# A two-layer decoder step on one core: router logits in column quarters, new states in row quarters, the first gather in column halves

## The chip, the cores and the metric

The kernel runs on one core of a Trainium2 chip. The metric is the device time of one execution in microseconds (us). The kernel is written by hand as one instruction program per engine (TensorE, VectorE, ScalarE, GpSimd, and SyncE, which issues most DMAs); each program runs in its own order, and semaphores tie them together.

## The reference, cut to what matters

One inference step of a decoder with two layers, model width D = 1024, on 512 prompt tokens and 64 sample tokens (8 sequences of 8), in float32. Each layer does:

```
h = rmsnorm(x) @ W_in              # u | q | k | v | g, each 512 wide
x = x + [pool_mix(u) | retention(q, k, v) * silu(g)] @ W_out
hf = rmsnorm(x)
group  = top-1 of hf @ w_rg (4 groups);  experts = top-2 of the 4 experts of that group
x = x + sum over the 2 experts: gate * (silu(hf @ w_gate[e]) * (hf @ w_up[e])) @ w_down[e]
# retention, per head of 128 (4 heads), state S is 128 x 128 for each sequence:
S_new = S * gamma^C + (k * k_decay)^T v     # returned for the prompt and for each sample sequence
```

There are 16 experts of inner width 256. The 20 router logits (4 groups and 16 experts) of a token are one 1024-long product with each column. The new retention states of the 8 sample sequences are outputs and are not used again in the step. A final rmsnorm ends it.

## The kernel before, in words

**Tiling.** The 576 tokens stand in five tiles of 128 rows; the last (LAST) holds the 64 sample tokens. The transposed activations have eight blocks of 128 along D (KC = 8). Large products of float32 are made of three fast ones: the weight is split into a high part (ScalarE, `w_hi` L1127 and `gu_hi` L1158) and a low part (VectorE, `w_lo` L2163 and `gu_lo` L2172), the rows likewise, and TensorE adds high x high, low x high and high x low. A matmul of plain float32 is two instructions on TensorE in the trace; a transpose is one.

**Order of a layer.** W_in with pool mixer and retention, W_out, routing, sixteen experts, then the expert outputs are added to x row by row. Layer 1 begins at about 399 us and repeats the order. Nothing plans this order at run time: each engine's program is written out in it, and the calls below stand in one function per engine.

**The logits.** The last quarter of W_out (`wout_mm`, L497 to L501) runs tile by tile. Between the matmuls of tile t stand the logits of tile t - 2 (`logits`, L1664): for each of the eight blocks, the tile's 128 activations are the stationary side and the 20 router columns (`wr`) stream. `ffn_rows` (L1452) then transposes tile t - 1 into PSUM, ScalarE (L1069) and VectorE (L2102) copy the two halves to `xT`, and the logits read `xT`. The logits of tiles 3 and LAST follow at the end, with `idle_turns` between them: matmuls on constants (`still`, L1469) whose results nobody reads.

**Routing.** VectorE (L1970 to L2024) takes the picks from the logits; TensorE counts positions in each expert (`pos_mm`) and builds the tables of row indices with twenty 32-column matmuls (L1890, L1891); VectorE turns these into `rowidx`; GpSimd's `gather` (L901) fetches up to 128 rows of an expert from DRAM (`xn_d`) with one indirect DMA each, into `hg[e % 3]`. ScalarE computes the exponentials of the gates (L1362), which need one table of functions, and then loads the one that holds Silu (`table`, L1028).

**The experts.** For expert e TensorE transposes the gathered rows (`rows_t`, L1481), ScalarE (`rows_hi`, L1178 and L1181) and VectorE write their high and low parts (`hgTh`, `hgTl`), TensorE multiplies by the gate and up weights (`expert`, L1543 to L1547 and L1473 to L1475), ScalarE and VectorE form the activation, TensorE multiplies by the down weights, and GpSimd scatters the result to `y_d` (L910). While expert 0 is multiplied, its successor's rows are transposed, and ScalarE casts the successor's weights.

**New sample states.** S * gamma is put into PSUM by a product of an identity and the old state (`late_old`, L1748), the new part is added on top (`late_new`, L1753: decayed keys as the stationary side, 128 rows of them, against `vb`, in which GpSimd has laid v out in eight blocks, one for each sequence, and zeroed the rows of the other sequences). ScalarE copies the result out (`late_state`, L1086) and SyncE stores it. Heads 2 and 3 do this around the table matmuls, in four steps (head, half of the sequences); heads 0 and 1 do it at the end of the layer from a copy of keys and values in DRAM (`end_state`, L1762 and L1765; the mask is ScalarE's `end_mask`, L1192), followed by four idle turns. The order around the tables in TensorE's program is:

```
late_new(L, 2, 0)                        # L1882, behind the positions
...                                      # table matmuls, tab_mm
for h, n in LATE_STEPS[1:]:              # L1893
    late_old(L, h, n); late_new(L, h, n)
idle_turns(3, 1)
pe.wait_ge(gat[0], 16 * used(L, 0, 0)); rows_t(0, t_mm, pair=True)
```

**Start.** TensorE runs eleven idle turns as soon as VectorE has cleared `still` (L2226); VectorE clears the empty rows of x right after (L2228).

## Time and profile before

| what | value |
|---|---|
| median of 3 runs | 815.85 us (815.0, 815.85, 815.87) |
| the profiled execution | 814.6 us, its span 812.8 us |
| mean granted TensorE clock | 0.994 of full speed |
| TensorE busy | 799.0 us, 98% of the span |
| VectorE busy | 599.8 us, 74% |
| ScalarE busy | 476.3 us, 59% |
| GpSimd busy | 326.3 us, 40% |

The span runs from the first to the last instruction; the execution's own time is 1.8 us longer. Busy times are sums over the engine's instructions, and the matmuls of TensorE overlap in the pipeline, so that one row's duration (0.39 us for a 512-column instruction) is longer than the distance to the next (0.23). In the timeline a bracket gives the idle time in front of a row and what ended it. All times in rows are microseconds from the start of the span.

### The profile page before, as it was taken

To read this page: it belongs to the slowest core of one execution; us is meant where nothing else is said; L and a number is where in the kernel's file an instruction comes from. 1 tells how busy PE (TensorE), PEld (TensorE's weight loads), DVE (VectorE), ACT (ScalarE), POOL (GpSimd) and SP (SyncE) were. 2 spreads that over 40 slices of the span, in tenths; PEclk is the share of its full clock that TensorE was granted. 3 is DMA by queue.
4 is the path that set the end of the run, shared out by engine and by line. 5 is a ranking of instruction groups with operands and counts; after the bars stand their busy time and mean duration, and the time that the engine had idled before them with its cause. 6 is when DMAs were issued, how large, how long until landed. Compare 5 with 4: busy or idle time off the path is not lost.

```text
span 812.8 us, 11902 instructions
## 1 busy us (share of the span) xinstructions
PE 799.0 (98%) x4078; PEld 638.9 (79%) x4078; DVE 599.8 (74%) x950; ACT 476.3 (59%) x808; POOL 326.3 (40%) x225
## 2 busy tenths in 40 slices
PE   9999999999999999999999999999999999999996
PEld 6887788878868888888588887888788678888861
DVE  5444646574789999999754456647757899999986
ACT  5633342622479888887663432443334798888874
POOL 0016995410042245664100199915001333665530
PEclk9999999999999999999999999999999999999998
DMA  8832223325939999998853222231387599999967
GB/s 294 290 113 66 77 78 105 105 79 191 412 137 379 369 365 384 395 371 292 275 175 118 74 79 76 55 98 71 105 325 305 202 417 367 383 381 392 335 237 290
DMA packets 57295, 188.18 MB, mean 232 GB/s; under 512 B 10862, under 2 KB 11886, under 8 KB 49036
## 3 DMA queue, kind: packets, MB, share of 16 engines
q1 hardware_dynamic: 44476, 156.57, 53.5%
q0 software_dynamic: 10368, 23.09, 7.7%
q10 hardware_dynamic: 2400, 7.87, 2.5%
q8 instruction: 29, 0.48, 0.2%
q14 instruction: 22, 0.18, 0.1%
HBM read 173.00 MB, written 29.39 MB: 249 GB/s over the span
## 4 chain that ended last, share of the span: by engine, by line
PE 88%; DVE 5%; DMA 3%; issue 1%; ACT 1%; SPq 0%; POOL 0%; ACTq 0%; POOLq 0%; DVEq 0%
PE ps L497 13%; PE ps L1473 12%; PE ps L1475 12%; PE ps L1474 11%; PE ps L501 10%; PE ps L500 10%; PE ps L1481 3%; PE ps L499 3%; PE ps L1672 2%; PE ps L1452 2%; DMA back<-y_d 2%; DMA hg<-xn_d,rowidx 1%; PE ps L1697 1%; PE ps L1712 1%; PE ps L1423 1%
## 5 line engine op out<-in xcount | busy, mean ns | idle before, releaser
L497 PE MATMUL ps<-wh,hT 128*128 128x512 f32 x408 | 163.5, 401 | 0.2
L910 POOL DMA_INDIRECT y_d<-y,rowidx x32 | 112.7, 3521 | 125.7 <-DVE y L2197 117.9
L2172 DVE TENSOR_TENSOR gul<-wgu,eh 128x1024 fp32r<-128x1024 f32 x128 | 150.1, 1211 | 0.3 <-ACT eh L1158 0.3
L2163 DVE SCALAR_TENSOR_TENSOR wl<-raw,gcol,wh 128x512 fp32r<-128x512 f32 x80 | 76.7, 961 | 77.2 <-ACT wh L1127 77.1
L1158 ACT ACTIVATE eh<-wgu 128x1024 fp32r<-128x1024 f32 x128 | 128.5, 1058 | 4.5 <-PE ps L1475 3.6
L501 PE MATMUL ps<-wh,lT 128*128 128x512 f32 x313 | 122.3, 391 | 0.0
L500 PE MATMUL ps<-wl,hT 128*128 128x512 f32 x313 | 121.9, 389 | 0.0
L1473 PE MATMUL ps<-eh,hgTh 128*128 128x512 f32 x240 | 96.6, 403 | 0.4 <-issue 0.4
L1475 PE MATMUL ps<-eh,hgTl 128*128 128x512 f32 x240 | 93.9, 391 | 0.0
L1474 PE MATMUL ps<-gul,hgTh 128*128 128x512 f32 x240 | 93.5, 390 | 0.0
L1127 ACT ACTIVATE wh<-raw,gcol 128x512 fp32r<-128x512 f32 x80 | 57.3, 719 | 59.6 <-PE ps L499 56.1
L497 PEld LDWEIGHTS ps<-wh,hT 128*128 128x128 f32 x408 | 76.7, 188 | 15.5 <-issue 0.9
L2177 DVE TENSOR_TENSOR dnl<-wdn,eh 128x1024 fp32r<-128x1024 f32 x64 | 75.2, 1209 | 2.1 <-ACT eh L1171 2.0
L501 PEld LDWEIGHTS ps<-wh,lT 128*128 128x128 f32 x313 | 58.7, 188 | 12.9
L500 PEld LDWEIGHTS ps<-wl,hT 128*128 128x128 f32 x313 | 59.0, 188 | 10.9
L1171 ACT ACTIVATE eh<-wdn 128x1024 fp32r<-128x1024 f32 x64 | 64.5, 1062 | 0.0
L886 POOL TENSOR_TENSOR winA<-uT 128x719 f32<-128x719 f32 x8 | 11.9, 1493 | 110.5 <-ACT uT L1233 110.3
L901 POOL DMA_INDIRECT hg<-xn_d,rowidx x32 | 38.1, 1189 | 43.7 <-PE ps L1481 35.1
L1475 PEld LDWEIGHTS ps<-eh,hgTl 128*128 128x128 f32 x240 | 45.0, 188 | 9.9
L1473 PEld LDWEIGHTS ps<-eh,hgTh 128*128 128x128 f32 x240 | 45.1, 188 | 9.2 <-issue 0.8
L1474 PEld LDWEIGHTS ps<-gul,hgTh 128*128 128x128 f32 x240 | 45.2, 188 | 8.4
L1473 PE MATMUL ps<-eh,actTh 128*128 128x512 f32 x120 | 49.9, 416 | 0.0
(271 smaller groups left out, 1630.6 us busy)
## 6 DMA issues: line engine op xcount, KB each, us to landing
wgu<-in_gate_up SPq DMA_DIRECT2D x64, 1024.0 KB, 12.6
wdn<-in_w_down SPq DMA_DIRECT2D x64, 512.0 KB, 12.1
raw<-in_w_in SPq DMA_DIRECT2D x79, 256.0 KB, 2.7
raw<-in_w_out SPq DMA_DIRECT2D x32, 256.0 KB, 2.8
back<-y_d SPq DMA_DIRECT2D x16, 512.0 KB, 5.9
s<-in_state_ret POOLq DMA_DIRECT2D x8, 512.0 KB, 4.2
xn_d<-xf ACTq DMA_DIRECT2D x8, 512.0 KB, 6.5
x_in<-in_x_cols SPq DMA_DIRECT2D x8, 288.0 KB, 5.2
```

Of the source, the lines that this page charges most:

```text
L497: pe.matmul(out, both, w_h, start=first, stop=False)
L500: pe.matmul(out, both, w_l, start=False, stop=False)
L501: return pe.matmul(out, l[:, t * P:(t + 1) * P], w_h, start=False, stop=final)
L910: pool.indirect_dma_start(out=y_d, out_offset=bass.IndirectOffsetOnAxis(ap=rowidx[:, 1, e:e + 1], axis=0), in_=y[s][:, :], in_offset=None, ...
L1158: sc.activation(gu_split(e, p)[:, :], gu_pair(wgu, wgu3, e, s, p), ACT.Copy).then_inc(ghi, 1)
L1171: sc.activation(dn_split(e, k)[:, :], dn_chunk(wdn, wdn3, e, s, k), ACT.Copy).then_inc(dhi, 1)
L1473: pe.matmul(out, hi_l, hi_r, start=first, stop=False)
L1474: pe.matmul(out, hi_l, lo_r, start=False, stop=False)
L1475: return pe.matmul(out, lo_l, hi_r, start=False, stop=final)
L2163: ve.scalar_tensor_tensor(out=wl[S % SPL][:, :], in0=raw[S % RAW][:, :], scalar=gcol[:, 0, L, s % KC:s % KC + 1], in1=wh[S % SPL][:, :].bi ...
L2172: ve.tensor_tensor(gu_pair(gul, gul3, e, s, p), gu_pair(wgu, wgu3, e, s, p), gu_split(e, p)[:, :].bitcast(F32), ALU.subtract).then_inc(glo, 1)
L2177: ve.tensor_tensor(dn_chunk(dnl, dnl3, e, s, k), dn_chunk(wdn, wdn3, e, s, k), dn_split(e, k)[:, :].bitcast(F32), ALU.subtract).then_inc(d ...
```

## The change

It does five things, in both layers.

1. **Logits of tiles 0 to 2.** The router columns become the stationary side, padded to 32 columns, and the tile's activations stream. The eight blocks of D go to four column quarters of one PSUM bank (`quarter_logits`), two blocks on top of each other in each. ScalarE copies the bank's 128 columns to `lgq` (`logits_out`), and one matmul with a table of ones, `quarters`, adds the four quarters and turns them back to tokens by columns (`sum_logits`). Both stand after W_out's matmuls of the tile, with `ffn_rows` between them. Tiles 3 and LAST stay as they were; one idle turn is added ahead of `ffn_rows(L, LAST)`.
2. **New states.** Keys and values of two heads are packed in the 128 rows: each quarter of 32 rows holds four sequences of one head. Four matmuls, each with one row quarter as both sides and each into a bank of its own, take the place of four with all rows (`new_states`). The masked values are four blocks wide, not eight. `late_old` of the second and third step moves ahead of the tables, the last and the new parts stand behind them. At the layer's end the same is done for heads 0 and 1 (`end_states`), with `end_mask` once for both heads and 16 idle turns where there were four.
3. **First gather.** VectorE writes indices of half rows (`halfidx`) ahead of `rowidx`; GpSimd gathers the left 512 columns of expert 0's rows and then the right ones. TensorE transposes the left half, multiplies blocks k = 0 and 1, then waits for the right half, transposes it, and goes on.
4. **ScalarE and VectorE behind the tables.** ScalarE does one late state before the exponentials and three after the rows of expert 0, and loads the Silu table after these. VectorE makes two of the three low parts of expert 0's first weights ahead of its wait for the exponentials.
5. **Start.** TensorE's idle turns wait for `ready0`, which VectorE signals when x's empty rows are cleared, and no longer for `still` alone.

```diff
--- before.py
+++ after.py
...
-        "turn": np.broadcast_to(np.arange(NT, dtype=f) * P, (P, 2 * NT, NT)),
+        "turn": np.broadcast_to(np.arange(NT, dtype=f) * P, (P, NT)),
+        "quarters": p[:, None] % 32 == np.arange(20)[None],
...
-        wr = tile("wr", [P, KC, 20])
+        wr_padded = tile("wr", [P, KC * 20 + 12])
+        wr = wr_padded[:, 0:KC * 20].rearrange("p (k n) -> p k n", k=KC)
...
+        lgq = tile("lgq", [P, 3, P], off=region + 28 * 1024)
...
-                sp.wait_ge(vb_done, NH * L + NH - LATE)
+                sp.wait_ge(vb_done, 2 * L + 1)
...
-                    sp.wait_ge(s_late, 4 * L + (4, 3)[j])
+                    sp.wait_ge(s_late, 4 * L + (4, 2)[j])
...
+            def gather_half(e, half, sem):
+
+                cols = slice(512 * half, 512 * half + 512)
+                pool.indirect_dma_start(out=hg[e % 3][:, cols], out_offset=None, in_=xn_d.rearrange("r (h d) -> (r h) d", h=2),
+                                        in_offset=bass.IndirectOffsetOnAxis(ap=halfidx[:, half:half + 1], axis=0),
+                                        bounds_check=half_bound, oob_is_err=False).then_inc(sem, 16)
...
                 for h in range(LATE, NH):
-                    if h == 2:
-                        pool.wait_ge(sg_done, NT * (L + 1))
-                        pool.wait_ge(o_mm, NT * L + LAST)
-                    if h == 3:
-                        pool.wait_ge(on_tr, NT * L + 5)
-                    pool.tensor_tensor(vb[h][:, :, :], over(zq(LAST, "v")[:, h * P:(h + 1) * P], DECB),
-                                       c("seqm").unsqueeze(2).to_broadcast([P, DECB, P]), ALU.mult).then_inc(vb_done, 1)
+                    last = pool.tensor_tensor(v_late[NSAMP * (h - LATE):NSAMP * (h - LATE) + NSAMP, :, :],
+                                              over(zq(LAST, "v")[0:NSAMP, h * P:(h + 1) * P], 4), seqm[0:NSAMP], ALU.mult)
+                    if h < NH - 1:
+                        link(last)
+                last.then_inc(vb_done, 1)
+                pool.wait_ge(vb_done, 2 * L + 1)
...
-                pool.wait_ge(tidx_done, L + 1)
-                for e in range(3):
+                pool.wait_ge(tidx_done, 2 * L + 1)
+                gather_half(0, 0, gat_left)
+                gather_half(0, 1, gat[0])
+                pool.wait_ge(tidx_done, 2 * L + 2)
+                for e in (1, 2):
...
+            def logits_out(L, t):
+
+                sc.wait_ge(lgq_mm, 3 * L + t + 1)
+                sc.activation(lgq[:, t, :], ps[7][:, t * P:(t + 1) * P], ACT.Copy).then_inc(lgq_out, 1)
...
-            def end_mask(L, h):
+            def end_mask(L):
 
                 sc.wait_ge(gain_ld, end_loads(L))
-                for b in range(DECB):
-                    last = sc.activation(vb[h][0:NSAMP, b, :], kv_end[0:NSAMP, LATE + h, :], ACT.Copy, scale=c("seqm")[0:NSAMP, b:b + 1])
+                for b in range(4):
+                    last = sc.activation(v_end[:, b, :], kv_end[:, 1, :], ACT.Copy, scale=c("seqm")[:, b:b + 1])
                 last.then_inc(vb_done, 1)
...
+                    if t >= 2:
+                        logits_out(L, t - 2)
...
+                logits_out(L, 2)
...
-                late_state(L, 2, 0)
                 late_state(L, 3, 0)
                 sc.wait_ge(most_done, L + 1)
                 sc.activation(gex[:, :, :], gds[:, :, :], ACT.Exp).then_inc(exp_out, 1)
                 sc.activation(small[:, 6:8, :], small[:, 4:6, :], ACT.Exp).then_inc(exp_out, 1)
 
-                table(ACT.Silu)
-                late_state(L, 3, 1)
-                late_state(L, 2, 1)
                 sc.wait_ge(xn_st, 16 * NT * (L + 1))
                 rows_hi(L, 0)
+                late_state(L, 3, 1)
+                late_state(L, 2, 0)
+                late_state(L, 2, 1)
+                table(ACT.Silu)
                 gu_hi(L, 1, 1, 0, range(2))
...
-            def rows_t(s, sem, pair=False):
-                for half in range(2):
+            def rows_t(s, sem, pair=False, halves=range(2)):
+                for half in halves:
...
+                        pe.wait_ge(gat[0], 16 * used(L, 0, 0))
+                        rows_t(0, t_mm, halves=(1,))
                         pe.wait_ge(hg_hi, rows_split(L, e, 0))
...
+            def quarter_logits(L, t):
+
+                if t == 0:
+                    pe.wait_ge(wlo, W_STEPS * L + WIN_STEPS + 12)
+                    pe.wait_ge(xw, 15 * L + 2 * NT + 2)
+                pe.wait_ge(hi_done, ffn_hi_done(L) + t + 1)
+                pe.wait_ge(lo_done, ffn_lo_done(L) + t + 1)
+                for k in range(KC):
+                    q = 32 * (k % 4)
+                    last = pe.matmul(ps[7][q:q + 32, t * P:(t + 1) * P], wr_padded[:, 20 * k:20 * k + 32], xT[:, k, t * P:(t + 1) * P],
+                                     start=(k < 4), stop=(k >= 4))
+                last.then_inc(lgq_mm, 1)
+
+            def sum_logits(L, t):
+
+                pe.wait_ge(lgq_out, 3 * L + t + 1)
+                last = pe.matmul(ps[0][:, 20 * t:20 * t + 20], lgq[:, t, :], c("quarters"), start=True, stop=True)
+                if t == 2:
                     last.then_inc(lg_mm, 1)
...
-            def late_new(L, h, n):
-
-                pe.wait_ge(vb_done, NH * L + h - LATE + 1)
-                pe.matmul(ps[B_LATE[h - LATE][n]][:, :], kd_late[:, h - LATE, :], vb[h][:, 4 * n:4 * n + 4, :],
-                          start=False, stop=True).then_inc(skv_mm, 1)
-
-            def end_state(L, h):
+            def new_states(banks, keys, values, first):
+
+                for h in range(2):
+                    for n in range(2):
+                        rows = slice(NSAMP * h + 32 * n, NSAMP * h + 32 * n + 32)
+                        last = pe.matmul(ps[banks[h][n]][:, :], keys[rows, :], values[rows, :, :], start=first, stop=True)
+                last.then_inc(skv_mm, 1)
+
+            def end_states(L):
 
                 pe.wait_ge(gain_ld, end_loads(L))
                 old = L + 1 < NL
                 if old:
-                    for n in range(2):
-                        pe.matmul(ps[B_END[L][h][n]][:, :], ident, s0_end[h][:, 4 * n:4 * n + 4, :], start=True, stop=False)
-                pe.wait_ge(vb_done, NH * L + NH - LATE + h + 1)
-                for n in range(2):
-                    last = pe.matmul(ps[B_END[L][h][n]][:, :], kv_end[0:NSAMP, h, :], vb[h][0:NSAMP, 4 * n:4 * n + 4, :], start=not old, stop=True)
-                last.then_inc(skv_mm, 1)
+                    for h in range(LATE):
+                        for n in range(2):
+                            pe.matmul(ps[B_END[L][h][n]][:, :], ident, s0_end[h][:, 4 * n:4 * n + 4, :], start=True, stop=False)
+                pe.wait_ge(vb_done, 2 * L + 2)
+                new_states(B_END[L], kv_end[:, 0, :], v_end, not old)
...
-            pe.wait_ge(still_set, 1)
+            pe.wait_ge(ready0, 4)
             idle_turns(7, 11)
...
-                    if t >= 2:
-                        logits(L, t - 2, range(0, 4))
                     wout_mm(L, 2 * KC - 2, t)
                     wout_mm(L, 2 * KC - 1, t)
-                    if t in (2, 3):
-                        logits(L, t - 2, range(4, KC))
+                    if t >= 2:
+                        quarter_logits(L, t - 2)
                     if t:
                         ffn_rows(L, t - 1)
-                logits(L, 2, range(4, KC))
-                idle_turns(3, 1)
+                    if t >= 2:
+                        sum_logits(L, t - 2)
+                idle_turns(3, 2)
...
-                late_new(L, 2, 0)
+                late_old(L, *LATE_STEPS[1])
+                late_old(L, *LATE_STEPS[2])
...
-                for h, n in LATE_STEPS[1:]:
-                    late_old(L, h, n)
-                    late_new(L, h, n)
+                late_old(L, *LATE_STEPS[3])
+                pe.wait_ge(vb_done, 2 * L + 1)
+                new_states(B_LATE, kd_late, v_late, False)
                 idle_turns(3, 1)
 
-                pe.wait_ge(gat[0], 16 * used(L, 0, 0))
-                rows_t(0, t_mm, pair=True)
+                pe.wait_ge(gat_left, 16 * (L + 1))
+                rows_t(0, t_mm, pair=True, halves=(0,))
...
-                    end_state(L, 0)
-                    end_state(L, 1)
-                    idle_turns(0, 4)
-            end_state(NL - 1, 0)
+                    end_states(L)
+                    idle_turns(0, 16)
+            end_states(NL - 1)
             own_rows(3)
-            end_state(NL - 1, 1)
             own_rows(LAST)
...
+            for half in range(2):
+                last = ve.tensor_scalar(halfidx[:, half:half + 1], ps[2][:, 0:1], 2.0, 2.0 * NO_ROW + half, ALU.mult, ALU.add)
+            last.then_inc(tidx_done, 1)
...
+            gu_lo(L, 0, 0, range(2))
...
-            gu_lo(L, 0, 0, range(3))
+            gu_lo(L, 0, 0, (2,))
```

## Rows read from the trace of the kernel before

**Rows 1.** The page, the chain that ended last: shares of the span by engine.
```profile
PE 88%; DVE 5%; DMA 3%; issue 1%; ACT 1%; SPq 0%; POOL 0%; ACTq 0%; POOLq 0%; DVEq 0%
```

**Rows 2.** Timeline, TensorE, layer 0: start, us, operation [idle, releaser].
```profile
231.79 0.18 PE L1890 MATMUL ps<-name_p,slot_of 128*128 128x32 bf16 x1 [0.89 <-DVE slot_of L2000]
...
238.22 1.09 PE L1481 MATMUL ps<-cst,hg 128*128 128x128 f32 x8 [0.32 <-DMA hg<-xn_d,rowidx]
239.20 0.50 PE L1543 MATMUL ps<-eh,hgTh 128*128 128x512 f32 x1
...
245.66 0.40 PE L1543 MATMUL ps<-eh,hgTh 128*128 128x512 f32 x1
```

**Rows 3.** Timeline, ScalarE, the same stretch.
```profile
235.78 1.28 ACT L1028 ACT_TABLE_LOAD   x1
...
237.18 0.58 ACT L1086 ACTIVATE s_out<-ps 128x512 f32<-128x512 f32 x1
...
239.85 2.00 ACT L1158 ACTIVATE eh<-wgu 128x1024 fp32r<-128x1024 f32 x2
243.67 1.06 ACT L1158 ACTIVATE eh<-wgu 128x1024 fp32r<-128x1024 f32 x1 [1.82 <-PE ps L1475]
244.64 0.58 ACT L1181 ACTIVATE hgTh<-ps 128x512 fp32r<-128x512 f32 x1
```

**Rows 4.** The chain in order of time, last quarter of W_out: start, us, what.
```profile
209.69 0.80 PE ps L1672 x8
210.49 0.33 PE ps L497
210.82 0.23 PE ps L500
...
212.75 0.92 PE ps L1452 x8
```

**Rows 5.** The chain in order of time, sample heads in column quarters.
```profile
168.76 0.87 PE ps L1742 x32
```

**Rows 6.** Timeline, VectorE and ScalarE, the copies of two tiles to xT.
```profile
210.62 0.68 DVE L2102 COPY xT<-ps 128x512 f32<-128x512 f32 x1
...
213.27 0.60 ACT L1069 ACTIVATE xT<-ps 128x512 f32<-128x512 f32 x1 [1.48 <-PE ps L1452]
```

**Rows 7.** Timeline, ScalarE: the nearest 128-column work, two in 0.68.
```profile
793.70 0.68 ACT L1098 ACTIVATE gdiag<-cst,pgate 128x128 f32<-128x128 f32 x2
```

**Rows 8.** Timeline, TensorE and VectorE, the end of layer 0.
```profile
390.28 1.96 PE L1762 MATMUL ps<-s_end,cst 128*128 128x512 f32 x4 [0.23 <-issue]
...
397.85 2.61 DVE L2288 SCALAR_TENSOR_TENSOR x<-back,pgate,back 128x512 f32<-128x512 f32 x3 [1.09 <-DMA back<-y_d]
```

**Rows 9.** Windows: us, busy PE, PEld, DVE, ACT, POOL; then PEclk, DMA, GB/s.
```profile
626.50:627.00 0.50, 0.50 (x1) 0.11 (x1) 0.47 (x2) 0.22 (x1) 0.50 (x1) 0.50 0.00 0
804.50:805.00 0.50, 0.26 (x1) 0.00 (x0) 0.50 (x1) 0.25 (x1) 0.00 (x0) 1.00 1.00 410
807.00:807.50 0.50, 0.00 (x0) 0.00 (x0) 0.50 (x1) 0.47 (x3) 0.00 (x0) 0.69 1.02 418
```

**Rows 10.** Timeline, GpSimd, the first two gathers of layer 0.
```profile
233.68 1.11 POOL L901 DMA_INDIRECT hg<-xn_d,rowidx  x1 [1.58 <-DVE rowidx L2006]
235.10 0.99 POOL L901 DMA_INDIRECT hg<-xn_d,rowidx  x1 [0.30 <-issue]
```

**Rows 11.** DMA issues: count, KB each, median us from issue to landing.
```profile
raw<-in_w_in SPq DMA_DIRECT2D x79, 256.0 KB, 2.7
...
kv_d<-z SPq DMA_DIRECT2D x2, 64.0 KB, 2.2
```

**Rows 12.** The page, costliest groups: busy us, mean ns, then idle before.
```profile
L2172 DVE TENSOR_TENSOR gul<-wgu,eh 128x1024 fp32r<-128x1024 f32 x128 | 150.1, 1211 | 0.3 <-ACT eh L1158 0.3
```

**Rows 13.** Timeline, TensorE and VectorE, the start.
```profile
1.01 4.53 PE L1469 MATMUL ps<-still 128*128 128x512 bf16 x11 [1.01 <-DVE still L2226]
...
1.23 0.91 DVE L2228 MEMSET x<- 64x1024 f32 x1 [0.27 <-issue]
```

More of the change, by code:

```diff
@@ L203, in build @@
         rowidx = tile("rowidx", [P, 2, NE], U32)
+        halfidx = tile("halfidx", [P, 2], U32)
         tab = region + 4096 * 3
@@ L310, in build @@
         on = [heads_tile(f"on{t}", d_at + 2048 * t if t < LAST else r12 + 10 * 1024) for t in range(NT)]
-        vb = [tile(f"vb{i}", [P, DECB, P], off=(d_at, d_at + 4096, gn_at, d_at + 4096)[i]) for i in range(NH)]
+        v_end = tile("v_end", [P, 4, P], off=d_at)
+        v_late = tile("v_late", [P, 4, P], off=gn_at + 2048)
         gu3_at, dn3_at = (s0_at[0], d_at), (gn_at, region + 4096 * 8)
@@ L335, in build @@
         gu3_ld = [sem(f"gu3_ld{h}") for h in range(2)]; dn3_ld = [sem(f"dn3_ld{k}") for k in range(2)]
-        gat = [sem(f"gat{i}") for i in range(3)]
+        gat = [sem(f"gat{i}") for i in range(3)]; gat_left = sem("gat_left")
         early_ld = [sem("early_ld0"), sem("early_ld1")]
@@ L1083, in late_state @@
             def late_state(L, h, n):
-                sc.wait_ge(skv_mm, 6 * L + LATE_STEPS.index((h, n)) + 1)
+                sc.wait_ge(skv_mm, 2 * L + 1)
                 sc.activation(s_out[h - LATE][:, 4 * n:4 * n + 4, :], ps[B_LATE[h - LATE][n]][:, :].rearrange("p (b e) -> p b e", b=4),
@@ L1256, in key_decay @@
                     sc.wait_ge(kv_mm, LAST * L + t - 1)
+                n = tokens(t)
                 for h in range(NH):
-                    dst = kd_late[:, h - LATE, :] if t == LAST and h >= LATE else kd[t % 2][:, h, :]
-                    last = sc.activation(dst, zq(t, "k")[:, h * P:(h + 1) * P], ACT.Copy,
-                                         scale=c("kdec", 1 + NL)[:, 1 + L if t == LAST else 0, h:h + 1])
+                    late = t == LAST and h >= LATE
+                    dst = kd_late[NSAMP * (h - LATE):NSAMP * (h - LATE) + NSAMP, :] if late else kd[t % 2][0:n, h, :]
+                    last = sc.activation(dst, zq(t, "k")[0:n, h * P:(h + 1) * P], ACT.Copy,
+                                         scale=c("kdec", 1 + NL)[0:n, 1 + L if t == LAST else 0, h:h + 1])
                 last.then_inc(kd_done, 1)
@@ L1664, in logits @@
             def logits(L, t, ks=range(KC)):
-                out = ps[0][:, 20 * t:20 * t + 20] if t < 3 else ps[1][:, 0:20] if t == 3 else ps[7][0:NSAMP, 0:20]
-                pe.wait_ge(wlo, W_STEPS * L + WIN_STEPS + 12)
+                out = ps[1][:, 0:20] if t == 3 else ps[7][0:NSAMP, 0:20]
                 pe.wait_ge(hi_done, ffn_hi_done(L) + t + 1)
@@ L1672, in logits @@
                     last = pe.matmul(out, xT[:, k, t * P:t * P + tokens(t)], wr[:, k, :], start=(k == 0), stop=(k == KC - 1))
-                if t >= 2 and ks[-1] == KC - 1:
+                if ks[-1] == KC - 1:
+                    last.then_inc(lg_mm, 1)
+            def quarter_logits(L, t):
[13 more added lines that the diff above has]
+                if t == 2:
                     last.then_inc(lg_mm, 1)
@@ L2033, in later_turns @@
                                   c("pair", 2 * NT).unsqueeze(3).to_broadcast([P, 2 * NT, 2, NE]), ALU.mult))
-            link(ve.tensor_tensor(reached[:, :, :], place_of[:, :].unsqueeze(2).to_broadcast([P, 2 * NT, NT]), c("turn", 2 * NT), ALU.is_ge))
+            link(ve.tensor_tensor(reached[:, :, :], place_of[:, :].unsqueeze(2).to_broadcast([P, 2 * NT, NT]), over(c("turn"), 2 * NT), ALU.is_ge))
             link(ve.tensor_reduce(turn1[:, :], reached[:, :, :], AX.X, ALU.add))
@@ L2224, in expert @@
                     early_sum(L, 1)
-            ve.memset(still[:, :], 0.0).then_inc(still_set, 1)
+            ve.memset(still[:, :], 0.0)
+            ve.memset(wr_padded[:, KC * 20:KC * 20 + 12], 0.0)
             ve.memset(msq[:, LAST:NT], 1.0)
```

37 lines of the change are left out of this document (19 added, 18 removed).

## The prediction, before the changed kernel was run

> **What bounds the kernel now.** I read the page's chain of waits first: nearly nine tenths of the span are TensorE's own work [rows 1], so outside a few places every microsecond that TensorE stands still or works longer goes straight into the time. Then I read the chain and the timelines of the four places that the change touches in layer 0 (and the same places in layer 1, about 398.6 us later): the last quarter of W_out with the logits (207 to 228 us), the routing and the first gather (228 to 246 us), the layer's end (389 to 400 us), and the start. The reader is to see which engine has slack in each. In the logits stretch TensorE has none. In the first expert TensorE waits for the gather, then runs on without a gap, and ScalarE beside it is idle for 1.82 us [rows 2, 3]. The experts after that repeat in a dense TensorE rhythm, so a delay at expert 1 is not given back.
>
> In these rows a plain float32 matmul of the code is two instructions ("x8" is four matmuls), a transpose is one.
>
> **Logits by column quarters (per layer).** Before, a tile of logits is two blocks of 0.80 us [rows 4], 1.60 us. After, it is 16 instructions with 32 columns of weights. The trace has that form: 32 such instructions for the four column quarters take 0.87 us [rows 5], so 16 take 0.44. The sum by the "quarters" table is two instructions with full weights, 0.10 each by the 0.80 for eight: 0.20. TensorE is spared 0.96 per tile, 2.9 for three tiles; one more idle turn (as long as one 512-column matmul, 0.23 [rows 4]) leaves 2.7.
>
> Against it stand waits that were not there, because TensorE's queue is in order. quarter_logits(0) now waits for VectorE's copy of the tile's second half, which ends at 211.30 [rows 6], while the twelve W_out matmuls, without the block of logits between them (0.80 and 0.10 for the restart after it), are done at about 211.05 [rows 4]: 0.3. And sum_logits stands right behind eight transposes of 0.92 [rows 4]. ScalarE must first take those (its copy starts 0.52 after the chain's transposes and lasts 0.60 [rows 4, 6]) and then make the new 128x128 copy, 0.34 by its nearest row [rows 7]. 0.52 + 0.60 + 0.34 is 1.46, so TensorE waits nearly 0.6 at each of three tiles. Behind that wait stand W_out's matmuls of the next tile. Sum of waits 0.3 + 3 x 0.6 = 2.1; net gain 0.6, of which I take **0.4 per layer**, since two more blocks per tile pay their restart. Bounds: 2.7 gained if nothing waits; nothing if each of the six blocks pays the 0.10 of a restart (0.33 against 0.23 [rows 4]).
>
> **Late states around the tables.** Two matmuls of old states now stand between the positions and the table matmuls, where one new state stood: 0.97 more (1.96 for two [rows 8]). In layer 0 TensorE idled 0.89 there [rows 2]; in layer 1 the granted clock is at its lower level (0.50, that is 1.2 GHz) just then and nothing is left over [rows 9]. So 0 to 0.5 of delay per layer; I take 0.2 for both together.
>
> **First rows by halves.** The two index operations take the place of the two that stood there, so GpSimd starts the left half when it started the whole, at 233.68 [rows 10]. A gather still has 128 indices and I keep GpSimd's 1.0 us for it; the right half starts 1.42 later [rows 10], lands near 239.2, and experts 1 and 2 follow one start later, which TensorE asks for only when most of expert 0 is done. The whole landed 4.5 after its start [rows 2, 10]. Half the bytes: 72 rows of 4 KB on average (576 tokens, two experts of 16 each) are 295 KB; loads of 256 and 64 KB land in 2.7 and 2.2 [rows 11], so 148 KB less are worth 0.4: left half at 237.8. Bounds: nothing (238.2), and 1.0 of GpSimd plus the smallest transfer's 2.2 (236.9). I take 237.8, since it scales between measured sizes.
>
> From there TensorE's first matmul comes 0.98 after its first transpose [rows 2]: 238.8. Four matmuls (k = 0, 1) take 1.0: 239.8. Only then, in queue order, come the four right transposes, 0.45: 240.25, and ScalarE has them at 240.45. Behind these rows ScalarE now has three late states and the Silu table, which it did before the rows until now. Its queue: right rows 0.5, three states at 0.5 [rows 3], table and its warming 1.40 (235.78 to 237.18), three weight casts at 1.0 (2.00 for two), expert 1's left rows 0.58: 6.9 in all, ending at 247.3. Before, these left rows were ready at 245.2 (244.64 + 0.58), and expert 1's first matmul ran at 245.66 without waiting. It now waits for 247.3: **1.65 late**. VectorE adds to it: expert 1's third subtraction (1.21 [rows 12]) can start only after ScalarE's third cast at 246.7 and its own second subtraction, then the product of expert 0 and the low rows follow, ready at 249.5, where TensorE, eight matmuls (1.95) after 247.3, would have asked at 249.25. With that 0.25, **1.9 per layer**. The chain that comes next (expert 0's activations, down weights, expert 1) starts from that transpose and moves with it. Bounds: 1.0 if the left half lands at 236.9, 2.3 if at 238.2.
>
> The gain of VectorE's reordering (two subtractions ahead of the wait for the exponentials) I cost at nothing: VectorE had them ready before TensorE asked, and ScalarE's rows hide it.
>
> The rule to weigh is the table's. The Trainium skill (ScalarE: Activation LUTs, What ACT_TABLE_LOAD costs) counts a drain of 1.38 us beside a load of 1.28, 2.66 us for a switch; by that ScalarE's queue would be 1.26 longer and the whole sum 2.5 larger. The trace has 1.40 from the load to the next work, and the row decides.
>
> **GpSimd, SyncE.** The masks of v shrink to half the rows and half the blocks; GpSimd idles there. The late stores now leave some 3 us later, and with them the loads of expert 3, which ScalarE asks for only in expert 2; I cost that at nothing, and up to 1 us if the weight stream has no such slack.
>
> **The layer's end.** Eight state matmuls, 0.97 each [rows 8], become four and a group of four in row quarters, and 4 idle turns become 16. No row shows row quarters. Column quarters run four at once [rows 5], so the group takes 0.97 as the lower bound and 3.9 (one by one) as the upper; I take the lower, since the form of the column quarters is nearest. 2.9 less and 12 turns of 0.22 more is 0.3 less; VectorE's first sum of the next layer starts at 397.85 on a DMA and takes half a tile of its 2.61 for three halves [rows 8], so TensorE can start at 398.55 at best, and 0.2 of the 0.3 is left. Once: **-0.2**, or +2.6 without the overlap.
>
> The Trainium skill (TensorE: Matmul & The Clock Gate, Measured speedup vs the span model) states 3.07 times for four row tiles of 512 columns; by that the group would be 1.26 and this term +0.1. No run here shows it yet.
>
> **Start.** TensorE's first idle turns wait for VectorE's clearing of x, done at 2.14 instead of 1.0 [rows 13]. The eleven took 4.53, 0.41 each, mostly at the lower clock. If the clock rises where it did, they end 0.15 after the first real matmul could start; if not, 1.2. I take 0.15.
>
> **At the kernel's end** the chain goes through the last scatter, the row loads and VectorE; the shorter masks on ScalarE leave it as it is: 0.
>
> **Sum.** 2 x (-0.4) + 0.2 + 2 x 1.9 - 0.2 + 0.15 = **+3.15 us**. The profiled execution took 814.6 us (span 812.8 and 1.8 around it) and would become 817.75. The median of the runs is 815.85, 1.25 above it; I put the difference on the median: **819.0 us**.
>
> **Rivals.**
> - *The clock falls ahead of expert 0.* TensorE's late states end at about 234.6 now (tables from 231.79 [rows 2] in twenty short instructions of 0.03, then 0.97 + 0.97 + 0.22), so it idles some 3.2 us before the left half; before, state matmuls filled this gap. At the end of the run it fell about 2.4 us after the last matmul (TensorE is busy for 0.26 of the window from 804.50, and the clock is at 0.69 in the one from 807.00 [rows 9]). At the lower level left transposes, four matmuls and right transposes take 1.5 us more, all ahead of ScalarE's queue: 3.0 for both layers, **822.0**. Against it: a fall that comes later costs less, since ScalarE is the bound by then.
> - *The left half lands at 236.9*, GpSimd's descriptors being cheaper for 2 KB rows: 0.9 per layer less, **817.2**. Against it: two starts stand 1.42 apart whatever they move.
> - *The packed logits pay in full* (the other side): if ScalarE's copies come early enough that TensorE never waits in the last quarter of W_out, 2.1 per layer come back, **814.8**. It outweighs the expert's delay once the waits stay under 0.5 per layer. For it: ScalarE is idle more than half of this stretch. Against it: the copy waits for the transposes in front of it in ScalarE's queue.
> - *Row quarters run one by one*: 2.8 more at the layer's end, **821.8**.
>
> **Chances.** Forecast 0.46, clock 0.17, early half 0.15, logits in full 0.14, row quarters 0.08. A difference under 0.2% (1.6 us) can't be told from none here. Slower takes the forecast, the clock, the row quarters and a rest of the early half, less some of the forecast's own spread (817.2 to 820.6): 0.67. Within: most of the early half and half of the logits, 0.20. Faster: 0.13, where full logits and an early half meet. The range from 814.7 to 822.2 leaves out the better half of the logits case and the worst of the clock.
>
> **What would show it.** Right: in the changed kernel's timeline TensorE idles about 1.6 us ahead of expert 1's first matmul, released by ScalarE's copy of its rows, and ScalarE is busy without a gap from the right half on; about 0.6 idle ahead of each sum_logits, released by ScalarE. The 16 quarter instructions show about 0.44. Wrong: expert 1 starts without a wait, or the left half lands over 1 us before the whole did, or the stretch from 207 to the last logits shrinks by over 2 us. The granted clock between the tables and expert 0 tells the second rival.

## The result, and the profile after

The changed kernel took 822.4 us at the median of 4 runs (820.9 to 823.43), the kernel before 815.42 beside it: 1.0076 times as long, with an interval from 1.0042 to 1.011. In a second set of runs, on another chip, it was 823.7 us against 815.54: 1.0097, from 1.0075 to 1.0119. So it is slower by 6 to 8 us, where 3.15 were forecast; the forecast range ended at 822.2, and the two medians lie 0.2 and 1.5 above that.

The page of the changed kernel, span and shares of the chain that ended last, answers [rows 1]:
```profile
span 820.1 us, 11935 instructions
...
PE 85%; DVE 5%; DMA 4%; ACT 4%; issue 2%; POOL 0%; ACTq 0%; POOLq 0%; DVEq 0%
```
ScalarE was 1% of the chain and is 4%, TensorE fell by 3. Where that happens is read from TensorE's timeline, layer 0, the rows that answer [rows 2]:
```profile
238.73 0.65 PE L1506 MATMUL ps<-cst,hg 128*128 128x128 f32 x4 [2.24 <-DMA hg<-xn_d,halfidx]
239.70 0.79 PE L1570 MATMUL ps<-eh,hgTh 128*128 128x512 f32 x1 [0.32 <-ACT hgTh L1199]
...
241.57 1.06 PE L1506 MATMUL ps<-cst,hg 128*128 128x128 f32 x4
...
249.62 0.50 PE L1570 MATMUL ps<-eh,hgTh 128*128 128x512 f32 x1 [1.38 <-DVE gul L2221]
```
Three things are to be seen. TensorE idles 2.24 us ahead of the left half, where it idled 0.32 ahead of the whole. The left half's four matmuls and the right half's transposes are long (0.79 where it was 0.50). And expert 1 starts at 249.62, not 245.66, behind a wait of 1.38. ScalarE's timeline, which answers [rows 3], has the reason for that wait:
```profile
242.66 0.60 ACT L1202 ACTIVATE hgTh<-ps 128x512 fp32r<-128x512 f32 x1 [2.74 <-PE ps L1506]
243.16 0.59 ACT L1107 ACTIVATE s_out<-ps 128x512 f32<-128x512 f32 x1
243.63 1.09 ACT L1107 ACTIVATE s<-ps 128x512 f32<-128x512 f32 x2
244.75 1.28 ACT L1044 ACT_TABLE_LOAD   x1
...
246.15 2.94 ACT L1179 ACTIVATE eh<-wgu 128x1024 fp32r<-128x1024 f32 x3
248.99 0.57 ACT L1202 ACTIVATE hgTh<-ps 128x512 fp32r<-128x512 f32 x1
```
Right rows, three states, table, three casts, expert 1's rows, without a gap: 242.66 to 249.56 is 6.9 us, and expert 1's first matmul follows at 249.62. The bracket on that matmul names VectorE, because a subtraction ended at nearly the same moment. But the matmul asks only for the first of three subtractions (L1569), and by VectorE's row that one was done at about 248.4:
```profile
247.23 3.50 DVE L2221 TENSOR_TENSOR gul<-wgu,eh 128x1024 fp32r<-128x1024 f32 x3 [2.11 <-ACT eh L1179]
```
So ScalarE's copy released it. In layer 1 TensorE's timeline says so itself:
```profile
650.42 0.50 PE L1570 MATMUL ps<-eh,hgTh 128*128 128x512 f32 x1 [0.48 <-ACT hgTh L1202]
```
And the windows of the same stretch (the first number behind the busy times is the granted clock) have the reason for the long matmuls, the lower level, 1.2 GHz:
```profile
239.00:240.00 1.00, 0.68 (x5) 0.45 (x4) 0.97 (x2) 0.66 (x2) 0.70 (x2) 0.67 0.22 74
240.00:241.00 1.00, 1.00 (x3) 0.81 (x3) 1.00 (x3) 0.00 (x0) 1.00 (x1) 0.50 0.54 94
...
243.00:244.00 1.00, 1.00 (x6) 0.79 (x6) 0.71 (x2) 1.00 (x3) 0.89 (x1) 1.00 0.44 172
```
The logits stretch, TensorE's timeline (before: [rows 4]):
```profile
212.88 0.64 PE L1711 MATMUL ps<-xT,wr 128*32 128x128 f32 x16 [0.41 <-DVE xT L2151]
213.45 1.09 PE L1477 MATMUL ps<-cst,x 128*128 128x128 f32 x8
214.96 0.40 PE L1718 MATMUL ps<-cst,lgq 128*128 128x20 f32 x2 [0.42 <-ACT lgq L1090]
215.21 0.48 PE L501 MATMUL ps<-wh,hT 128*128 128x512 f32 x1
```
The three forecast waits for ScalarE are there in each layer, and so is the wait for VectorE's copy (0.41, where 0.3 was forecast).

The next table takes both traces apart at the same landmarks of TensorE's timeline: how much longer than in the profile of the kernel before each stretch took, in us (two numbers: layer 0 and layer 1). The last column is a second profile of the kernel before, from the experiments.

| stretch | forecast | changed | changed again | before again |
|---|---|---|---|---|
| start to W_out's last quarter | +0.15 | +1.43 | +0.52 | +0.48 |
| that quarter with the logits | -0.4, -0.4 | +0.27, +0.24 | +0.33, +0.29 | +0.03, 0.00 |
| to the table matmuls | +0.1, +0.1 | -0.01, -0.58 | 0.00, -0.57 | +0.64, -0.58 |
| to the first rows' transposes | -0.4, -0.4 | -1.18, -0.94 | -1.19, -0.93 | -0.15, +0.14 |
| to expert 0's activations | +2.3, +2.3 | +3.79, +3.07 | +3.76, +3.79 | -0.03, +0.01 |
| experts 1 to 15 | 0, 0 | +0.24, +0.58 | +0.27, -0.48 | +0.52, -0.12 |
| layer 0's end to layer 1 | -0.2 | -0.24 | +0.53 | +0.36 |
| layer 1's front | 0 | +0.08 | +0.18 | +0.30 |
| last expert to the end | 0 | +0.55 | +2.10 | +0.70 |
| sum | +3.15 | +7.30 | +8.60 | +2.30 |

So one stretch, the first expert, is the largest term, as forecast; of the others most are a little worse than forecast and the two ahead of the first rows better; and some vary from one execution to the next by as much as they are worth. The kernel before does that too: its clock fell ahead of the tables in layer 1 in the first profile [rows 9] and in layer 0 in the second, which is why the stretch to the tables shows -0.6 in layer 1 for the changed kernel, and +0.64 and -0.58 for the kernel before again.

### The profile page after: what moved, and what is told of

It is laid out like the page before. It is cut to its first block, busy times and chain, and to the rows that moved or that the text cites. A ratio compares the mean times of both kernels' runs of the same rounds, so it can differ in the third digit from the quotient of the medians.

```text
span 820.1 us, 11935 instructions
## 1 busy us (share of the span) xinstructions
PE 793.5 (97%) x4104; PEld 630.3 (77%) x4104; DVE 597.1 (73%) x955; ACT 469.6 (57%) x790; POOL 322.7 (39%) x227
## 4 chain that ended last, share of the span: by engine, by line
PE 85%; DVE 5%; DMA 4%; ACT 4%; issue 2%; POOL 0%; ACTq 0%; POOLq 0%; DVEq 0%
PE ps L501 12%; PE ps L1498 11%; PE ps L1500 11%; PE ps L1499 11%; PE ps L505 9%; PE ps L504 9%; PE ps L1506 3%; PE ps L503 3%; DMA wgu<-in_gate_up 3%; PE ps L1494 1%; PE ps L1477 1%; PE ps L1743 1%; PE ps L1758 1%; PE ps L1448 1%; DVE x L2013 1%
## 5 line engine op out<-in xcount | busy, mean ns | idle before, releaser
L920 POOL DMA_INDIRECT y_d<-y,rowidx x32 | 108.3, 3385 | 128.9 <-DVE y L2246 128.3
L981 POOL TENSOR_TENSOR xf<-x,gain 64x512 f32<-64x512 f32 x4 | 5.1, 1267 | 114.9 <-ACT xf L1070 114.9
```

What stands on the lines that cost most here:

```text
L920: pool.indirect_dma_start(out=y_d, out_offset=bass.IndirectOffsetOnAxis(ap=rowidx[:, 1, e:e + 1], axis=0), in_=y[s][:, :], in_offset=None, ...
```

## The experiments

All are timed against the kernel before on their own chip; "us less" is against the changed kernel unless said otherwise.

**The changed kernel again.** No edit.

> The changed kernel once more, beside the three below. Both theories: 820 to 823.5 us, as in its four runs. If the run-to-run spread comes from how early the granted clock falls ahead of expert 0, runs with a lower mean clock are the longer ones.

823.7 us (821.49 to 824.4), ratio 1.0097 [1.0075, 1.0119]. The clock falls in the same place. Its five runs have a mean granted clock of 0.988 to 0.992, the nine of the kernel before beside them 0.994 to 0.998; within the five the lower clock isn't the longer run.

**Idle turns ahead of the left half.**
```diff
-                idle_turns(3, 1)
+                idle_turns(3, 10)
                 pe.wait_ge(gat_left, 16 * (L + 1))
```


> Nine more idle turns on TensorE (0.22 us each, 2.0 in all) in the gap of 2.24 us ahead of the left half of the first gather; nothing else is changed. Theory A (the granted clock falls in that gap, its lower level stretches everything up to the right half's transposes, and ScalarE's queue behind the rows starts that much later): the clock stays at its upper level through 238 to 246 us, expert 1's first matmul comes 1.6 to 2 us earlier in layer 0 and 0.9 to 1.5 in layer 1; time 2.5 to 3.5 us less than the changed kernel, and less spread from run to run. Theory B (ScalarE's queue alone sets expert 1, the clock is beside the path): at most 0.5 less.

822.83 us, ratio 1.0085 [1.0062, 1.0107]: not told apart from the changed kernel. TensorE's timeline:
```profile
239.64 0.65 PE L1506 MATMUL ps<-cst,hg 128*128 128x128 f32 x4 [0.39 <-DMA hg<-xn_d,halfidx]
...
249.24 0.50 PE L1570 MATMUL ps<-eh,hgTh 128*128 128x512 f32 x1 [1.54 <-DVE gul L2221]
```
The gap is filled and the clock stays up behind it (1.00 from 240 to 244 us), and from the rows to expert 0's activations it takes 12.73 and 12.74 us (changed: 14.02 and 13.30; before: 10.23 in both). But the wait at expert 1 stays, since ScalarE's queue is as long as in the changed kernel. So expert 1's first matmul comes only 1.3 and 0.6 us earlier, counted from the first transposes, less than theory A expected and, in this place, more than theory B's 0.5. In this profile the clock was at 0.50 from 229 to 232.6 us, ahead of the turns, and the tables came 0.9 later than in the changed kernel.

**ScalarE's old order.** The lines moved:
```diff
-                sc.wait_ge(xn_st, 16 * NT * (L + 1))
-                rows_hi(L, 0)
                 late_state(L, 3, 1)
                 late_state(L, 2, 0)
                 late_state(L, 2, 1)
                 table(ACT.Silu)
+                sc.wait_ge(xn_st, 16 * NT * (L + 1))
+                rows_hi(L, 0)
```


> The changed kernel with ScalarE's three late states and the Silu table put back ahead of the rows of expert 0. Theory A: the 3.0 us fit only in part into ScalarE's 2.2 us of idling, the left rows come 0.6 later, expert 1 then starts without a wait (1.38 and 0.48 us of TensorE idling go); 0.3 to 1.2 us less than the changed kernel over both layers. Theory B: the whole expert delay of 3.8 and 3.1 us shrinks to about 0.6 each: 5 to 6 us less.

821.91 us, ratio 1.0079 [1.0059, 1.0099]; not told apart either. The wait at expert 1 is gone in both layers, and the stretch takes 14.08 and 12.95: nothing won in layer 0. TensorE now waits 0.99 for the left rows, and the windows of this kernel show the lower clock longer, to past 246 us:
```profile
239.00:240.00 1.00, 0.40 (x4) 0.16 (x2) 0.94 (x2) 0.99 (x3) 0.70 (x2) 0.68 0.20 74
243.00:244.00 1.00, 1.00 (x5) 0.81 (x4) 0.02 (x1) 0.65 (x2) 0.41 (x1) 0.50 0.79 213
245.00:246.00 1.00, 1.00 (x4) 0.81 (x3) 1.00 (x2) 0.84 (x1) 0.00 (x0) 0.50 0.62 238
246.00:247.00 1.00, 1.00 (x5) 0.78 (x5) 1.00 (x2) 0.00 (x0) 0.00 (x0) 0.91 0.53 205
```
**Both, and the table between the halves.** The nine turns, and on ScalarE:
```diff
+                late_state(L, 3, 1)
+                late_state(L, 2, 0)
+                late_state(L, 2, 1)
                 sc.wait_ge(xn_st, 16 * NT * (L + 1))
-                rows_hi(L, 0)
-                late_state(L, 3, 1)
-                late_state(L, 2, 0)
-                late_state(L, 2, 1)
+                rows_hi(L, 0, (0,))
                 table(ACT.Silu)
+                rows_hi(L, 0, (1,))
```


> The nine idle turns, and ScalarE's order new: three late states ahead of the left rows (in its 2.2 us of idling), the Silu table between left and right rows, where ScalarE waits for TensorE. Theory A: clock at its upper level, expert 1 without a wait in both layers; from the first transposes to expert 1's first matmul 7.5 to 7.9 us (before 7.44, changed 10.9 and 10.2); 5.5 to 6 us less than the changed kernel, so within 0.2% of the kernel before. Theory B: the same place as with ScalarE's old order alone.

In its place it did nearly what theory A said: expert 1 starts without a wait, 8.10 and 7.94 us behind the first transposes, and expert 0's activations come after 10.93 and 10.75 us, 0.7 and 0.5 more than before. And the time did not move: 824.0 us, ratio 1.01 [1.0076, 1.0124]. The 3 us came back behind it. Experts 3 to 5 took 2.3 us (layer 0) and 2.0 us (layer 1) longer than before. The waits of ScalarE in this kernel from 255 to 300 us (engine, line, what for: us in total, times, longest) name the cause:
```profile
ACT eh L1179 <- DMA wgu<-in_gate_up: 5.5, 4, 2.2
```
It had no such wait before. SyncE's queue in that kernel:
```profile
240.30 1.76 SPq L789 DMA_DIRECT2D out_new_ret_sample<-s  x1
249.10 2.12 SPq L654 DMA_DIRECT2D wgu<-in_gate_up  x2
```
and in the kernel before:
```profile
238.71 0.43 SPq L785 DMA_DIRECT2D out_new_ret_sample<-s  x1
244.21 0.91 SPq L650 DMA_DIRECT2D wgu<-in_gate_up  x2
```
Expert 3's weights are asked for only when the two late states have landed in DRAM, and everything that follows is in the same queue. They now start 4.9 us later: the last store leaves 1.6 later, and takes 8.7 us to land (at 249.03) where it took 5.4. The queue also waits there for the first three gathers, but the last of these had landed at 247.00. In the changed kernel itself the weights started 6.5 later, but expert 1 was late as well and hid most of it:
```profile
250.71 0.81 SPq L654 DMA_DIRECT2D wgu<-in_gate_up  x2
```

**Expert 3's weights ahead of these waits**, added to the kernel above:
```diff
                     sp.dma_start(o["new_ret_sample"][L, LATE + j], s_out[j][:, :, :]).then_inc(late_st, 16)
+                load_gu(L, AHEAD, 0)
...
                 sp.wait_ge(late_st, 64 * (L + 1))
-                load_gu(L, AHEAD, 0)
```


> The kernel with nine idle turns, late states ahead of the rows and the table between the halves, with one more edit: SyncE issues expert 3's gate and up weights behind the two state stores, and no longer waits until these have landed. Theory C (taking away ScalarE's delay had uncovered the weight stream, which started 4.9 us later than before): the waits of experts 2 to 5 (2.3 us of lateness in layer 0, 2.1 in layer 1) shrink to under 0.5 per layer; 3.5 to 5 us less than with the turns and the table alone. If the stream is late for another reason (the transfers themselves are slower), no change within 0.5.

818.29 us, ratio 1.0037 [1.0023, 1.0052]: clear of 1.01 [1.0076, 1.0124], the kernel without this edit. Experts 3 to 5 take 0.03 and 0.02 us longer than before. SyncE's queue in this kernel:
```profile
241.51 1.52 SPq L654 DMA_DIRECT2D wgu<-in_gate_up  x2
```
This settles the second cause: the weight stream behind the late stores, most of whose price the late first expert had hidden.

**The old start.** TensorE waits for `still` alone again.
```diff
...
-            pe.wait_ge(ready0, 4)
+            pe.wait_ge(still_set, 1)
             idle_turns(7, 11)
...
```


> The changed kernel, but TensorE's idle turns at the start wait for still alone, as before. Theory C (the loss is a sum of separate places, and the start is one): the first real matmul comes as before, 5.8 us instead of 6.5, and the stretch to W_out's first transposes is 1.2 us shorter; 1.0 to 1.4 us less than the changed kernel. Theory D (everything ahead of the experts is slack, because the weight stream that starts behind the late stores sets the experts): 0 to 0.3 less.

822.44 us, ratio 1.0093 [1.0079, 1.0107]: not told apart. In the profile the first real matmul came at 5.75 (before 5.78; changed 6.51 and 6.17), yet W_out's last quarter began 0.36 later than before (changed 1.43 and 0.52; the kernel before in its second profile 0.48). So the new start has a price of 0.4 to 0.8 at the first matmul; further on the spread covers all but the 1.43, and the time doesn't show it.

**Sums one tile later.**
```diff
+                    if t >= 3:
+                        sum_logits(L, t - 3)
                     if t >= 2:
                         quarter_logits(L, t - 2)
...
-                    if t >= 2:
-                        sum_logits(L, t - 2)
                 idle_turns(3, 2)
                 ffn_rows(L, LAST)
+                sum_logits(L, 2)
```


> The changed kernel, but TensorE adds up a tile's quarter logits one tile later, when ScalarE's copy has long been made (the last one behind the transposes of LAST). Theory C: the three waits of 0.42 us per layer go, and with them a restart each; from the first to the last transposes of W_out's last quarter 15.2 to 15.5 us instead of 16.6 (before 16.3); 2.0 to 2.8 us less over both layers. Theory D: the waits go, but the time falls by at most 0.5.

In the place: 1.63 and 1.66 us less than before in the two layers, 1.9 less than the changed kernel, so the waits were what ate the gain. In the time: 820.5 us, ratio 1.0064 [1.0034, 1.0095], which overlaps the changed kernel's. In the profile layer 0 gave it back: 1.24 at experts 3 to 5, with 4.5 us of ScalarE's waits for weights, and 1.89 at expert 15, behind VectorE's wait for row loads. The nine runs fall apart by the clock: four with a mean of 0.996, the level of the kernel before, took 816.96 to 818.09 us; four with 0.987 to 0.992 took 822.12 to 828.26; the ninth, with 0.995, took 820.5. The profile is of one of the slower four, so where the clock stayed up in the others isn't seen.

**All together.** Turns, order, early loads, later sums, old start, and twelve idle turns ahead of the last row loads (`idle_turns(B_END[NL - 1][0][0], 16)`, not 4).

> All of these together (idle turns, late states and table, early loads, later sums, old start), and twelve more idle turns ahead of the last row loads, where the clock fell in one of the profiles. Theory C: the places add up, 9 to 11 us less than the changed kernel, so 811 to 814 us, 0.2 to 0.6% faster than before. Theory D: as the early loads alone.

815.84 us, ratio 1.0004 [0.999, 1.0017]: 7 us come back, and the kernel is where the kernel before was, not faster. Theory C's 811 to 814 us were not reached. From W_out's first transposes to expert 0's activations TensorE is 1.1 us ahead of before in layer 0 and 1.5 in layer 1; the layer's end and the kernel's end give it back. The chain at the end of layer 0, in order of time, no longer runs through TensorE:
```profile
376.66 5.65 DMA back<-y_d
382.31 0.03 issue
382.33 1.28 DVE back L2327
383.62 0.34 DVE act L2260
```
The row loads of expert outputs set when VectorE comes to expert 15's activations.

**The same without the gather's idle turns** (`idle_turns(3, 1)` again).

> The kernel with all waits filled, without the nine idle turns ahead of the first gather's left half. What did the clock cost by itself, now that ScalarE's queue is no longer behind the rows? Theory E (the clock): it falls in the gap of 2.2 us, and the transposes and eight matmuls up to about 242 us run at its lower level; 1.2 to 1.8 us per layer, 2.4 to 3.6 us more than with the turns. Theory F (only ScalarE's queue counted): within 0.8.

814.41 us, ratio 0.9993 [0.9983, 1.0003]. In the place theory E was right: 12.31 and 13.30 us against 10.71 and 10.73, so the lower clock costs 1.6 and 2.6 there, as TensorE's timeline of layer 1 shows (0.80 for the first matmul, 1.12 for the transposes):
```profile
633.57 1.12 PE L1507 MATMUL ps<-cst,hg 128*128 128x128 f32 x4 [2.29 <-DMA hg<-xn_d,halfidx]
...
634.79 0.80 PE L1571 MATMUL ps<-eh,hgTh 128*128 128x512 f32 x1
```
In the time it was wrong: no loss against the kernel with the turns. In the profile without turns the clock stays up ahead of the tables, where it fell with them (226.1 to 229.5 us, and the same place in layer 1), which is worth 0.9 per layer; layer 0 from its experts to its end is 1.3 shorter, and the end of the kernel 1.0. Yet within this kernel the time goes with the clock: five runs with a mean of 0.993 or more took 812.64 to 813.86 us, seven with 0.992 or less 813.9 to 815.83. Why the turns win in their place and not in the time isn't settled; the two kernels ran on different chips.

**The whole first gather**, in the kernel with all waits filled, the table ahead of the rows.
```diff
-                gather_half(0, 0, gat_left)
-                gather_half(0, 1, gat[0])
                 pool.wait_ge(tidx_done, 2 * L + 2)
-                for e in (1, 2):
+                for e in range(3):
...
```


> The kernel with all waits filled, but expert 0's rows gathered whole, and the Silu table behind the late states, ahead of the rows. Theory E (the halves pay once nothing stands behind them): the rows come 1.1 us later, the second wait and restart of 0.5 go; 1.0 to 1.6 us more over both layers. Rival: the third start on GpSimd (1.3 us) delays the next gathers and the stores behind them, and so the weight stream; then whole is 0 to 1 us less.

814.53 us, ratio 0.9987 [0.9971, 1.0002]. From the tables to expert 0's activations it takes 16.7 and 16.5 us (16.7 and 16.4 before), 0.7 and 0.5 more than with halves (16.0 in both). So in their place the halves are worth half a microsecond in a layer, as theory E had it, and the time doesn't show it.

**Two of three sums later.** `sum_logits(L, 2)` stands behind `ffn_rows(L, 3)` again.

> The kernel with all waits filled, but the last tile's sum stands behind its own transposes again (one wait of 0.42 per layer); the profile of all_waits_filled had the granted clock at its lower level from 226 to 229 us, right behind a logits stretch without any wait. If the shorter stretch brought that fall, this one has the clock up, and takes 0.5 to 1.5 us less; if not, 0.5 to 1 us more.

815.04 us, ratio 0.9996 [0.9983, 1.0008]. Nothing told apart; the clock falls ahead of the tables in this profile too (227.3 us), and that stretch is 0.9 longer than before. The logits stretch is still 1.3 shorter than before here, so this run alone decides little; but the next one shows the same fall with the old logits.

**The kernel before again.**

> The kernel before once more, for a second profile of it. If the late landing of the last row loads is part of the change, act of the last expert to the end takes 28.5 to 29.0 us as in the first profile; if it varies between executions of any kernel here, it may take 29.3 to 31. The same for the start: W_out's first transposes at 207.2 or up to 0.7 later.

816.85 us, span 815.1. Start 0.48 later, last expert to the end 0.70 longer, and the lower clock from 228.1 to 231.5 us of layer 0, where the first profile had it in layer 1 [rows 9]. So neither the change nor a shorter logits stretch is needed for a fall at that place. In the chain of this profile the last row loads land later than the 6.80 us that the first one had:
```profile
796.42 7.44 DMA back<-y_d
```
The changed kernel's second profile:
```profile
802.08 8.12 DMA back<-y_d
```
So part of the late end is spread. The edited kernels whose chain ends in the same way had 7.7 to 8.6; whether the change adds to it stays open.

## Why the prediction was right in kind and half in size

**First expert.** ScalarE's queue was right row for row: 6.9 us were worked out from the right rows to expert 1's rows, and 6.9 measured in both layers; expert 1 then waits for ScalarE's copy of its rows, as named. The wait is 1.38 and 0.48 us in the first profile and 1.50 and 1.52 in the second, where 1.6 was forecast. VectorE adds to it as named, about 0.13 and not 0.25 (TensorE's product with the low rows starts 0.36 behind the matmul in front of it, where the others stand 0.23 apart). And where idle turns hold the clock and nothing else is changed, the stretch is 2.5 longer than before, and 2.3 was forecast.

Two terms in front of that queue were off. The left half landed 3.35 and 3.41 us after GpSimd's start, not 4.1 (the lower bound was 3.2, the rival of the early half), and the stretch up to it is 0.8 and 0.5 better than forecast. And the clock rival happened. TensorE idled 2.2 us, not 3.2; the granted clock was at 0.50 from 239.3 to 242.7 us in layer 0, beginning 0.6 after TensorE had taken up work again, and from 642.1 to 645.5 in layer 1, beginning 1.9 after. The stretch took 1.5 us more than forecast in layer 0 and 0.8 in layer 1, in the second profile 1.5 in both, which is what the rival had.

That rival's 822.0 us is the time that came nearest, and this is partly luck. The first profile is 4.15 us longer than the forecast: the first expert has 2.3 of it, the start 1.3, the logits 1.3 and smaller terms 1.4, and 2.1 came back ahead of the tables and with the early left half.

The clock and ScalarE's queue hide each other, so the experiments show their worth only together. Later than before from the first transposes to expert 0's activations, us:

| | rows behind ScalarE's queue | rows ahead of it |
|---|---|---|
| clock falls | +3.8, +3.1 | +2.1, +3.1 |
| idle turns hold it | +2.5, +2.5 | +0.7, +0.5 |

(Upper right: the kernel with all waits filled but the turns, whose other edits lie elsewhere; its lower level lasted 3.4 us in layer 0 and 6.8 in layer 1, that of the upper left 3.4 in both.) Neither cure brings more than 1.7 in a layer by itself, both bring 2.6 to 3.1.

**Logits.** This step failed: a gain of 0.4 per layer was forecast, a loss of 0.25 measured. The waits were right (TensorE stands 0.59 at each sum, from the transposes' 0.92 to the sum at 214.96; 0.6 was forecast). The work was mis-sized: the 16 quarter instructions take 0.57 us, not the 0.44 scaled from 32 short ones [rows 5], and the sum 0.25, not 0.20. Over three tiles that is 0.54, the wait for VectorE's copy adds 0.11, and the 0.65 are the whole miss.

**SyncE's queue.** This is the step that was missed furthest, though the changed kernel hardly shows it: the later stores were put at some 3 us later, and costed at nothing and at most 1 us. The last one leaves 6.0 later (244.75, before 238.71), and expert 3's weights start 6.5 later. In layer 0 expert 1 is late as well, and experts 3 to 5 lose 0.02. In layer 1 of the first profile, where expert 1 waits only 0.48, they lose 1.05, and from 655 to 700 us ScalarE waits for weights:
```profile
ACT eh L1179 <- DMA wgu<-in_gate_up: 4.1, 3, 1.6
```
As soon as the first expert is mended, the late stream costs 2.3 and 2.0 us there.

**Late states, layer's end.** The two old states ahead of the tables cost nothing in layer 0 (the sum had 0.1). Row quarters run together, the answer to [rows 8] in TensorE's chain of the changed kernel:
```profile
394.74 3.67 PE ps L1811 x8
398.41 1.07 PE ps L1801 x8
```
1.07 for eight instructions against 3.67 for eight with all rows: the lower bound of 0.97 was nearly right. The whole term was -0.24 where -0.2 was forecast; but the second profile has +0.53 and the kernel before again +0.36, so this near hit lies within the spread. The ratio is 3.4; the Trainium skill (TensorE: Matmul & The Clock Gate, Measured speedup vs the span model) gives 3.07, and the measurement decides here. For the table, 1.40 us stand again from the load at 244.75 to the next work at 246.15, so the Trainium skill's drain of 1.38 beside it (ScalarE: Activation LUTs, What ACT_TABLE_LOAD costs) doesn't show on this queue.

**Start.** The idle turns ended at 7.07, 1.3 behind the time at which the first real matmul started before (5.78): the chain has them on the path.
```profile
2.20 4.87 PE ps L1494 x11
7.07 1.05 PE ps L1619 x4
```
0.15 was taken and 1.2 was the other bound; this profile paid 1.43, the second one, with 4.32 us for the eleven turns, 0.52. The kernel before took 4.53 and 4.88 for them in its two profiles, and shows a spread of 0.48 there by itself.

**The kernel's end** was costed at 0 and came to +0.55 and +2.10, open as said.

## What to carry to other kernels

When a chain is shortened in one place, look at what stands second there before trusting the gain: here the clock, ScalarE's queue and the weight stream lay on top of each other, and each hid the next. For every step that is moved, follow its stores too: a load that waits for a store to land moves with it, and so does all that stands behind that load in its queue. Work that seems free to take off an engine in a gap (here, TensorE's state products ahead of the gather) may be what keeps its clock up.

## What was not expected of the hardware

Where the clock falls differs between executions of one kernel: the kernel before had the lower level at 626.3 to 629.7 us in one profile and at 228.1 to 231.5 us in the other. Holding it in one gap by idle turns saved 1.6 and 2.6 us there and showed nothing in the time, on two chips; in the profile with the turns the lower level stood ahead of the tables instead. A store that left 1.6 us later landed 4.9 later, since it took 8.7 us to land and not 5.4. And eight instructions by row quarters, into four banks, take 1.07 us where eight by all rows take 3.67.
